# Shift and scale of the second layer's experts moved from the latent attention into retention

**Profile.** One profiled execution on the slowest core, in us unless ns is written; L12 is line 12 of the kernel. 1 busy time (PEld: TensorE's weight loads), 2 busy tenths in 40 slices (PEclk: granted clock), 3 DMA queues, 4 the chain that ended last, 5 costly groups with the idle time before them and its releaser, 6 DMA issues.

```text
span 923.5 us, 12083 instructions
## 1 busy us (share of the span) xinstructions
PE 857.3 (93%) x4369; PEld 476.6 (52%) x4370; DVE 326.9 (35%) x592; ACT 172.5 (19%) x342; POOL 164.4 (18%) x272
## 2 busy tenths in 40 slices
PE   6999999999998999999789779999799999999985
PEld 3787444444445555545354357764445554555441
DVE  2826776953204111111011166775611111111103
ACT  2100112212003222122011031340322212221111
POOL 0023000000006322211011042300642221111011
PEclk9999999999998999999899879999999999999999
DMA  9999989998393699999999965679699999399995
GB/s 321 387 335 375 377 325 375 348 348 350 145 359 147 262 423 422 394 424 421 422 424 420 348 259 183 254 301 402 244 359 423 405 407 425 134 406 422 422 376 162
DMA packets 69685, 317.15 MB, mean 343 GB/s; under 512 B 9975, under 2 KB 10106, under 8 KB 44302
## 3 DMA queue, kind: packets, MB, share of 16 engines
q1 hardware_dynamic: 61274, 304.42, 82.4%
q0 software_dynamic: 4976, 8.40, 3.6%
q10 hardware_dynamic: 3396, 3.80, 1.3%
HBM read 311.31 MB, written 15.20 MB: 354 GB/s over the span
## 4 chain that ended last, share of the span: by engine, by line
PE 74%; DMA 18%; DVE 3%; issue 2%; ACT 2%; SPq 1%; ACTq 0%; POOL 0%; DVEq 0%; POOLq 0%
PE bank L914 12%; PE bank L732 12%; DMA ring<-in_moe_w_up 8%; PE bank L932 8%; PE bank L901 8%; PE bank L773 6%; DMA h<-outs 6%; PE bank L876 5%; PE bank L673 4%; DMA outs<-arena,row_id 2%; PE bank L1155 2%; PE bank L725 1%; DMA turned<-row_late 1%; PE bank L559 1%; PE bank L1109 1%
## 5 line engine op out<-in xcount | busy, mean ns | idle before, releaser
L914 PE MATMUL bank<-ring,arena 128*64 128x256 f32 x1088 | 130.1, 394 | 16.7 <-DMA ring<-in_moe_w_up 16.5
L932 PE MATMUL bank<-ring,arena 128*64 128x512 f32 x480 | 112.2, 609 | 6.0 <-issue 6.0
L1777 DVE TENSOR_TENSOR arena<-bank,arena 128x256 f32<-128x256 f32 x34 | 20.9, 615 | 271.6 <-PE bank L914 271.6
L914 PEld LDWEIGHTS bank<-ring,arena 128*64 128x64 f32 x1088 | 83.7, 142 | 63.8 <-issue 32.9
L1530 DVE SCALAR_TENSOR_TENSOR part<-ring,cpad,part 128x1024 f32<-128x1024 f32 x84 | 112.2, 1336 | 3.1 <-DVE part L1530 0.7
L732 PE MATMUL bank<-ring,xnT 128*128 128x512 f32 x256 | 111.2, 592 | 0.0
L901 PE MATMUL bank<-ring,arena 128*64 128x512 f32 x480 | 106.3, 595 | 0.0
L732 PEld LDWEIGHTS bank<-ring,xnT 128*128 128x128 f32 x256 | 48.4, 190 | 59.4 <-issue 59.3
L876 PEld LDWEIGHTS bank<-arena,y 128*128 128x128 f32 x544 | 64.0, 197 | 14.6 <-issue 14.6
L876 PE MATMUL bank<-arena,y 128*128 128x128 f32 x544 | 67.2, 283 | 0.1
L932 PEld LDWEIGHTS bank<-ring,arena 128*64 128x64 f32 x480 | 34.0, 140 | 64.5 <-issue 62.5
(11 more groups left out here) (304 smaller groups left out, 870.6 us busy)
## 6 DMA issues: line engine op xcount, KB each, us to landing
ring<-in_moe_w_up SPq DMA_DIRECT2D x64, 1024.0 KB, 12.4
ring<-in_moe_w_gate SPq DMA_DIRECT2D x56, 1024.0 KB, 14.4
ring<-in_moe_w_down SPq DMA_DIRECT2D x56, 1024.0 KB, 15.6
ring<-in_w_mod SPq DMA_DIRECT2D x48, 1024.0 KB, 11.5
ring<-in_ret_w_in SPq DMA_DIRECT2D x24, 1024.0 KB, 8.0
ring<-in_w_mod_kv SPq DMA_DIRECT2D x8, 1024.0 KB, 12.5
ring<-in_ret_w_out SPq DMA_DIRECT2D x8, 1024.0 KB, 12.7
arena<-in_moe_w_down SPq DMA_DIRECT2D x2, 2048.0 KB, 11.9
```

The source lines that it names most:

```text
L914: ins = pe.matmul(bank[1 + f][e * 64:(e + 1) * 64, 0:256], xgT[:, k, e * 64:(e + 1) * 64], w(2 + e, k)[:, f * 256:(f + 1) * 256], start=(k ...
L932: ins = pe.matmul(bank[6 + n2][e * 64:(e + 1) * 64, :], hidT[:, k, e * 64:(e + 1) * 64], w(4 + e, k)[:, n2 * 512:(n2 + 1) * 512], start=(k ...
```

**Old kernel.**

| what | value |
|---|---|
| time, median of 3 runs (lowest to highest) | 921.85 us (920.72 to 926.84) |
| the profiled execution, its span | 925.25 us, 923.5 us |
| TensorE busy, VectorE busy | 857.3 us (93%), 326.9 us (35%) |
| DMA, mean over the span | 343 GB/s |
| stretch 131 to 147 us (retention): VectorE busy, DMA share, rate | 14.89 us of 16, 0.92, 348 GB/s |
| stretch 195 to 211 us (retention): VectorE busy, DMA share, rate | 14.63 us of 16, 0.83, 314 GB/s |
| stretch 620 to 660 us (end of the attention): TensorE busy, DMA share | 34.63 us of 40, 0.76 |
| share of the chain that ended last | TensorE 74%, DMA 18%, VectorE 3% |

**Task.**

```python
c_act = jax.nn.silu(c)
for layer in range(DEPTH):
    mod = c_act @ w_mod[layer] + b_mod[layer]
    sh1, sc1, g1, sh2, sc2, g2 = jnp.split(mod, 6, axis=-1)
    if layer < N_A:
        xn = modulate(rms_norm(h, norm_mix[layer]), sh1, sc1)
        mix = retention_mixer(xn, positions, ret_w_in[layer], ret_w_out[layer])
    else:
        kv_mod = c_act @ w_mod_kv + b_mod_kv
        ...
        mix = mla_attention(xn, ...)
    h = h + g1[:, None, :] * mix
    xn = modulate(rms_norm(h, norm_ffn[layer]), sh2, sc2)
    h = h + g2[:, None, :] * grouped_moe(xn, ...)
return rms_norm(h, final_norm)
```

**Change tried.** Vectors (1,3) and (1,4), four mods, come ahead of the two gates (1,2) and (1,5) and are now the last ones of retention, whose rounds have two and three mods in turn and none in the last. The attention keeps the four mods of the two gates, and its output weights come last among its items, so that the first expert weights follow them in the ring. The sums, the copy and the final additions of vectors 10 and 11 (the new numbers) move to retention's end; the load of the spare down weights comes after the first four expert weights in both layers.

```diff
-MODV = [... (2, 0), (2, 1)] + [(1, i) for i in range(6)]
+MODV = [... (2, 0), (2, 1)] + [(1, i) for i in (0, 1, 3, 4, 2, 5)]
-ROW_PAIRS = [(3, 4), (6, 7), (8, 9), (11, 12)]
+ROW_PAIRS = [(3, 4), (6, 7), (8, 9), (10, 11)]
-LATE_MOD = 20
+LATE_MOD = 24
-MODS_PER_ROUND = (0, 0, 0, 1, 2, 2, 2, 2, 2, 2, 2, 1)
+MODS_PER_ROUND = (0, 0, 0, 2, 3, 2, 3, 2, 3, 2, 3, 0)
-MLA_ITEMS = [("kva", 0), ("qa", 0), ("kvb", 0), ("qb", 0)] + [("mod", m) for m in range(LATE_MOD, LATE_MOD + 6)]
-MLA_ITEMS += [("wo0", 0), ("wo1", 0)] + [("mod", m) for m in range(LATE_MOD + 6, N_MOD)]
+MLA_ITEMS = [("kva", 0), ("qa", 0), ("kvb", 0), ("qb", 0)] + [("mod", m) for m in range(LATE_MOD, N_MOD)] + [("wo0", 0), ("wo1", 0)]
...
-                if l:
-                    outside_down()
                 for j in range(4):
                     ahead(j)
-                if l == 0:
-                    outside_down()
+                outside_down()
...
-                pe.wait_ge(rows_copied, 3 + l)
+                pe.wait_ge(rows_copied, 4)
...
-                        if (i, tt, n) == (0, 0, 0):
-                            row_sum(11, mla_bank[6])
-                        if (i, tt, n) == (0, 1, 1):
-                            row_sum(12, mla_bank[6])
...
-                if r in (7, 9):
-                    copy_rows(0 if r == 7 else 1, bank[4])
+                if r in (5, 7, 9):
+                    copy_rows((r - 5) // 2, bank[4])
             copy_head(3, 1)
-            copy_rows(2, bank[4])
+            copy_rows(3, bank[4])
...
-            copy_rows(3, mla_bank[6])
             experts(1)
...
             scales(2, MOD_COL[1] + 8, cols[:, :, 14])
+            vectors(3, cols[:, :, 10:12])
+            scales(3, MOD_COL[1] + 32, gcol[:, :, 3])
...
-            mod_main(23, (2, 3))
-            for m in range(24, N_MOD):
-                mod_main(m)
-            vectors(3, cols[:, :, 10:12])
-            scales(3, MOD_COL[1] + 32, gcol[:, :, 3])
+            mod_main(27, (2, 3))
             ffn_vectors(1, mla_bank[2])
             router_prep(1)
             mixed(1, (1, 3, 4, 0))
```

More of the change, by code:

```diff
@@ L73, in constants @@
     return c
-MODV = [(0, 0), (0, 1), (0, 2), (0, 3), (0, 4), (0, 5), (2, 0), (2, 1)] + [(1, i) for i in range(6)]
+MODV = [(0, 0), (0, 1), (0, 2), (0, 3), (0, 4), (0, 5), (2, 0), (2, 1)] + [(1, i) for i in (0, 1, 3, 4, 2, 5)]
 FIRST_MOD = 4
@@ L1047, in _ @@
             pe.wait_ge(kr_mult, 2)
-            gate_sum(10, 0, mla_bank[5])
-            gate_sum(10, 1, mla_bank[3])
+            gate_sum(12, 0, mla_bank[5])
+            gate_sum(12, 1, mla_bank[3])
             pe.wait_ge(lat_norm, 2)
@@ L1063, in _ @@
                 if b == 2:
-                    pe.wait_ge(mod_stored, MOD_STORED[(10, 1)])
+                    pe.wait_ge(mod_stored, MOD_STORED[(12, 1)])
                 for j in range(2):
@@ L1808, in _ @@
             modulate(2, xnT, 2, MOD_COL[1])
-            mod_main(20)
-            mod_main(21)
+            mod_main(24)
+            mod_main(25)
             dve.wait_ge(kr_raw, 1)
@@ L1829, in _ @@
                 dve.tensor_scalar(qaT[:, j, :], mla_bank[0][:, j * SEQ:(j + 1) * SEQ], lat_gain[:, 1 + j:2 + j], None, ALU.mult).then_inc(qaT_ready, 1)
-            gate_store(10, 0, mla_bank[5])
-            gate_store(10, 1, mla_bank[3])
+            gate_store(12, 0, mla_bank[5])
+            gate_store(12, 1, mla_bank[3])
             for b in (2, 4):
-                mod_main(22, (b // 2 - 1,))
+                mod_main(26, (b // 2 - 1,))
                 dve.wait_ge(kv_done, b)
@@ L1838, in _ @@
                 dve.tensor_copy(vm[:, b // 2, 512:1024], mla_bank[(5, 6, 7, 0)[b]][:]).then_inc(kv_dve, 1)
-            mod_main(22, (2, 3))
+            mod_main(26, (2, 3))
             dve.wait_ge(kr_ready, 5)
@@ L1847, in _ @@
                                       mla_bank[5 + f][:].rearrange("p (f s) -> p f s", f=2), w, ALU.mult).then_inc(qr_mult, 1)
-            mod_main(23, (0, 1))
+            mod_main(27, (0, 1))
             for b in (2, 4):
```

**Forecast.** TensorE was to wait for VectorE's third mods in retention, and the output projection to set the pace at the attention's end. The terms, +14.5 - 10 = +4.5 us, gave 926 us, range 914 to 936.

**Effect.** New time over old: 1.0040, so close to no change.

The changed kernel takes 927.76 us (median of 20 runs, 923.13 to 933.1) against 924.21 us before (20 runs, 920.72 to 929.29): a ratio of 1.0040, with a 95% interval of 1.0024 to 1.0056, that is 2.2 to 5.2 us slower. Retention lost about 13.6 us and the end of the attention won about 9.

The account below looks back on a forecast made before the run.

Parts of the forecast that it names:

- both mechanisms: Retention: TensorE stalls for VectorE's third mod in rounds 6 and 10; attention's end: the column wait goes, the projection sets the pace.
- The two terms: Retention's loss of 14.5 us and the gain of 10 us at the attention's end, summing to +4.5 us.
- the retention term: Retention, rounds with added mods: TensorE's stalls, less 2 us from gate hand-overs, were to cost 14.5 us.
- The gain at the attention's end: Attention's output projection: without the wait for shift and scale columns, last product and addition follow by 647, 10 us less.
- The stalls of rounds 6 and 10: Retention: TensorE needs the third mod, before only the first, and waits for VectorE: 8 us in round 6, 7 in round 10.
- Round 8: Retention's round 8: a stall of TensorE of about 1.5 us.
- Gate hand-overs: Two gate hand-overs that left TensorE waiting were to return 2 us.
- The loads: Retention: 8.4 MB, 24 us at 348 GB/s against some 11 us of free DMA share, mostly hidden under the stalls.
- The way to a clear loss: The DMA's missing 13 us come on top of VectorE's stalls, giving about 938 us; slower by over 1%: chance 0.28.

**Why the prediction was right.**

Forecast were 926 us and a loss of 4.5 us; measured were 927.76 us and a loss of 3.7 (2.2 to 5.2). Direction and size held, and so did both mechanisms: VectorE's third half-vector makes TensorE wait in retention, and the wait for the columns leaves the attention's end. The two terms nearly cancelled as forecast. That the retention term came out so close, 13.6 us against 14.5, is in part luck, as shown below. The 926 us were counted from 921.85 us, the median of three runs; from the 924.21 us of twenty runs the same sum gives 928.7.

The main cause of the measured loss: in retention TensorE had to sum the third half-vector ("mod") of rounds 6 and 10 in the round in which VectorE multiplied it. In round 10 TensorE's wait ended with the half-vector itself; in round 6 it ended with VectorE's store of the first half of a gate, which stands behind the three half-vectors in its program. Round 6 went from 17.05 to 25.54 us and round 10 from 17.05 to 23.23, 14.7 us together. With the sum of round 10 alone put a round later, that round took 17.04 us again and the kernel 921.25; with both sums put a round later, and the second half of the gate in a bank of its own, the kernel took 918.41 us, 0.6% less than before the change instead of 0.4% more.

- **The gain at the attention's end, forecast 10 us.** The stretch from the output projection to the second experts' first gather fell from 50.8 to 42.0 us, 8.8 less. The size was off by about 1 us because the 16 small matmuls inside the projection took 1.88 us, where 0.9 had been allowed. (The 0.434 us per matmul that the forecast used are 0.429 by the row that it names, 13.73 us for 32; in this projection the first 40 took 0.435 each.) The reason was right: in the kernel before, with nothing but VectorE's wait for the columns put behind the mixed output, 7.6 us were won (916.00 us).
- **The stalls of rounds 6 and 10, forecast 8 and 7 us.** They were 8.5 and 6.2, but not made up as forecast. VectorE had the third mod of round 6 at 140.0 us, 20.2 us into the round and not 22.2. Three mods took 15.35 us and not 16.2: the first operation of a vector's first half, which reads one tensor, takes 0.75 us where 1.3 had been put in for every mod, and the others follow each other at 1.31 us. And VectorE began its mods 4.9 us after the round's start, not 6. The waits alone were 5.05 and 3.81 us. The rest is the sums that the change brought into these rounds, a gate's two halves and a scale, and the lower clock of the work behind the waits (2.07 us where the first half-gate took 1.02, 1.92 where the sum ahead of the wait took 1.05). The forecast had no term for these 5.8 us, and its waits were some 6 us too long: the two misses cancelled, which is luck.
- **Round 8, forecast 1.5 us.** It did not change (17.05 us): VectorE had the second mod, which TensorE needs there, at 178.1 us, ahead of TensorE's sum at 178.55.
- **Gate hand-overs, where TensorE waited for the store of one half of a gate before it summed the other, forecast 2 us back.** Rounds 4 and 7 took 0.9 and 1.35 us less; but a half-gate's sum now stands in round 3 and costs 0.9 us there. With it the loss up to retention's output projection is 13.6 us, forecast 14.5.
- **The loads, forecast to lie mostly under the stalls.** They did: TensorE waited for no weights in rounds 4 to 11 of the changed kernel. With the stalls taken away it waited 1.32 and 1.04 us for them, with the DMA engines' mean busy share at 1.04 and about 400 GB/s. The way to a clear loss, in which the missing DMA time comes on top, did not come about.

On the price of a mod, the Trainium skill's page "VectorE: DVE Perf Modes" (Mode 2×_2P — use both read ports for one tensor) says that a float32 operation with a single tensor source can use both read ports and runs at twice the rate of one with two tensor sources. This trace agrees in direction, with a ratio of 1.7: 0.75 us for `tensor_scalar`, which has one tensor source, and 1.31 for `scalar_tensor_tensor`, which has two, both over 1024 elements per partition.

The 1.5 us less between retention's and the attention's output projection (387.39 to 385.86 us) don't count for the change: with only VectorE's order at the attention's end altered in the kernel before, which leaves this stretch as it was, it took 385.34 us. That is the scatter of single executions, like the up to 2 us by which the untouched first part differs from profile to profile. What causes this scatter stays open. Retention's 13.6 us less the 8.8 us of the attention's end leave 4.8 us, inside the measured 2.2 to 5.2.

**What to carry to other kernels.**

A slack engine that gets one more item per stage may still sit in the chain, if another engine in the same stage must take that item's result: compare when the result is ready with when it is needed, stage by stage, not the busy shares (VectorE was 35% busy over the span and yet held up TensorE by 9 us). Where an in-order engine waits for a slow transfer that only later work needs, move the wait behind the urgent work before moving the transfer itself: here that reordering alone won 0.8%, while the move of loads and sums lost 0.4%. When one limit lies under another, as the loads lay under VectorE's products, removing the first gives only part of its price back: 10.5 us of 14.7, and 2.4 of the missing 4.2 were waits for loads.

**What the runs showed of the hardware.**

A stall of a few microseconds can cost more than its own length. After 5.05 us without a matmul TensorE's granted clock was 0.50 for the next sums, the lower of its two levels (1.2 GHz); after 3.81 us likewise. The windows of the kernel after, each gap and then what follows it (length of the window, busy us and count of TensorE, its weight loads, VectorE, ScalarE, GpSimd, then TensorE's granted clock, DMA share, GB/s):

```profile
136.50:141.00 4.50, 0.00 (x0) 0.00 (x0) 4.43 (x6) 0.00 (x0) 0.00 (x0) 0.98 1.03 405
141.00:143.00 2.00, 1.82 (x2) 0.50 (x2) 0.12 (x1) 0.00 (x0) 0.00 (x0) 0.50 1.03 406
216.00:219.70 3.70, 0.00 (x0) 0.00 (x0) 3.63 (x4) 0.00 (x0) 0.00 (x0) 0.95 1.02 423
219.70:222.70 3.00, 2.95 (x9) 1.28 (x10) 0.53 (x2) 0.00 (x0) 0.00 (x0) 0.50 1.01 421
```

The matmuls behind the gap take up to twice as long, 1.3 to 1.6 us more at each (the sums, and in round 10 the transposes behind them, against the same work at full clock); by the start of the next round's projection, 13.75 and 13.84 us long, the clock is back. The Trainium skill's page "TensorE: Matmul & The Clock Gate" (What's actually happening) describes the low clock as the resting state that activity lifts, and these rows agree. In the kernel before, the wait of 3.75 us ahead of the projection's last eight matmuls was followed by a granted clock of 0.55 from 649.4 to 651.5 us. The waits of 1.32 and 1.04 us in the kernel with both sums put a round later left it at 1.00. One fall came with no gap at all: in the run with VectorE's order alone altered the clock was 0.55 and 0.50 from 190.9 to 194.4 us, behind 16 small matmuls (64x2) in retention, and cost 1.7 us; the four other profiles show 1.00 over the same work. What brought it about is not shown.

The DMA engines had more to give in retention than the kernel before asked of them: 347 GB/s at a share of 0.92 from 115 to 147 us before, 401 at 1.03 after.
